# Both low halves of every weight block on DVE in the projection of a hybrid encoder layer

## The chip, the cores and the metric

One Trainium2 chip, all 8 cores. Each core computes 64 of the 512 tokens of the output. The time is the device time of the slowest core in microseconds.

## The reference

One layer over x of 512 tokens x 2048. Shapes: one input projection of 2048 x 4608 columns (8 query heads, 2 key and 2 value heads of 128, and three Hyena projections of 1024), an output projection of 2048 x 2048, 16384 experts.

```python
h = layer_norm(x, ln0_g, ln0_b)
proj = h @ w_in[l]                       # q | k | v | hyena (v, x1, x2)
attn = windowed_gqa(q, k, v, rel_bias, sink[l])
kf = implicit_filters_fft(...)
hyo = hyena(hy, conv_w[l], conv_b[l], kf, hy_bias[l])   # short conv, then x2*(h2*(x1*(h1*v)))
mix = group_rms_norm(jnp.concatenate([attn, hyo], -1), mix_norm_g[l])
mix = mix @ w_out[l]
h = layer_norm(alpha * h + mix, ln1_g[l], ln1_b[l])
ffn = peer(h, peer_wq[l], peer_subkeys[l], peer_u[l], peer_v[l])
h = layer_norm(alpha * h + ffn, ln2_g[l], ln2_b[l])
```

`peer` picks 16 experts for each of 8 heads per token by product keys, gathers their rows of `peer_u` and `peer_v`, and sums.

## The kernel before

The work comes in three stages, each a block of its own in which every engine runs a list of instructions written out by hand, held together by semaphores; a stage starts when all engines have left the one before it.

The opening stage (up to 147 us) normalises x, builds the Hyena filters' spectra, and writes the normalised rows as two parts, `xs` (in the trace `h0T_split`): a high part rounded for the fast matmul type (fp32r), and a low part, the rest.

The projection stage (147 to 437 us) multiplies by the weights. These come as 44 blocks (`block_order`), each of 128 partitions x 2048, in two pieces of 1024, 88 pieces in all. Block 2k of the first eight is a key or value block (`kv`), block 2k+1 a query block (`q`). Blocks 8 to 15 are `hy` and `q` in turn, 16 to 31 `hy` and `x2` in turn, and 32 to 43 come in threes, `hy`, `out`, `out`: 32, 35, 38 and 41 are `hy`. A `kv` or `hy` block is wide: 48 matmuls over 320 or 512 columns; the others have 8 or 12 matmuls.

A piece takes this path (`WeightSplit`, lines 108 to 151). SyncE loads it into one of RAW = 4 places of `raw` (`raw_weights`), once the low half of the piece four before it has been made (`load`). ScalarE writes its high half, `high` (L140), into one of SLOTS = 3 places of `split` (`in_w_split`), once PE is done with the block three before it. Then `low` (L146) subtracts: raw minus high gives the low half. PE waits for both low halves of its block, each counted by a semaphore of its own (`lo_ready[0]` for even pieces, `lo_ready[1]` for odd ones). Before the change, POOL makes the low half of the even piece of each block, and DVE that of the odd one. The low halves of blocks 0 and 1 are made in the opening stage in the same way, and the change leaves these alone.

DVE has other work in the projection, in order with its low halves: `prepare` (tables, once, after the low halves of block 2), `side_taps` after each `hy` block (seven instructions, L1022 to L1031, on the columns that ScalarE has scaled at L1112; their last, L1031, is an addition over 16 elements per partition), the softmax of the attention (`scores`), the attention's norm after block 30, and the side convolution of x2, `x2_convolution` (L1036 to L1045), after block 35. After block i, DVE makes the low half for block i + 3. POOL has in the projection stage only a copy of the core's own tokens at its start, and then its low halves.

The last stage (from 437 us) does the long convolutions, the output projection, the norm, and, from about 620 us, the experts with their gathers.

Of the kernel before, what the change touches and what calls it, by code (L numbers as in the profile page):

```python
# [48 lines left out]
SLOTS = 3  # L49
# [679 lines left out]
def block_order():  # L729

    order = []
    for n in range(2 * NKV):
        order += [("kv", n), ("q", n)]
    for n in range(4):
        order += [("hy", n), ("q", 4 + n)]
    for n in range(4, 12):
        order += [("hy", n), ("x2", n - 4)]
    for n in range(4):  # L740
        order += [("hy", 12 + n), ("out", 2 * n), ("out", 2 * n + 1)]
    return order
# [22 lines left out]
def projection_stage(nc, at, w, xs, own, mixT, consts, bias, bias_landed, a, v_tok, x1_tok, x2,  # L765
# [7 lines left out]
    with Scope(nc, at) as s, Scope(nc, hidden_at) as dead, Scope(nc, bias_at) as after_bias, \  # L773
# [72 lines left out]
        ORDER, TASKS = block_order(), projection_tasks()  # L846
        own_seg = OWN_AT // SEG

        def big_index(kind, i):
            return i if kind == "kv" else 2 * NKV + i  # L850
# [138 lines left out]
        @block.vector  # L989
        def _(dve):  # L990
            links = Chain(dve, chain)

            def prepare():
                dve.wait_ge(tables, 16 * N_TABLES)
                dve.wait_ge(bias_landed, 32)

                gates, gate_bias = taps[:, HC:3 * HC, :], tap_bias[:, HC:3 * HC]
                norms = rcol[:, :, :].rearrange("p o c -> p (o c)")
                dve.tensor_tensor(gate_bias, gate_bias, norms, ALU.mult)
                links.link(dve.tensor_tensor(gates, gates, norms.unsqueeze(2).to_broadcast([P, 2 * HC, 3]), ALU.mult))  # L1000

                seams = seam[:, :].unsqueeze(1)
                NS = NSEG - 1
                dve.tensor_tensor(edge_taps[:, :, :, 0], taps[:, 0:NC, 0:1].to_broadcast([P, NC, NSEG]),
                                  seams.to_broadcast([P, NC, NSEG]), ALU.mult)
                dve.tensor_tensor(edge_taps[:, :, 0:NS, 1], taps[:, 0:NC, 2:3].to_broadcast([P, NC, NS]),
                                  seams[:, :, 1:NSEG].to_broadcast([P, NC, NS]), ALU.mult)
                dve.tensor_tensor(edge_taps[:, :, NS, 1], taps[:, 0:NC, 2], seam[:, 0:1].to_broadcast([P, NC]), ALU.mult)

                dve.tensor_tensor(bias[:, :, :], bias[:, :, :],  # L1010
                                  key_mask[:, :].unsqueeze(1).to_broadcast([P, PAIRS_Q, WIN]), ALU.add
                                  ).then_inc(tables_ready, 1)
                dve.wait_ge(tables_ready, 1)

            def side_taps(b, j):

                src, dst = segments(acc[:, b % BANKS, :]), segments(conv[:, j % RING, :])
                NS = NSEG - 1
                if j >= 1:
                    dve.wait_ge(done, j)  # L1020
                dve.wait_ge(centre, j + 1)
                dve.tensor_tensor(edges[:, 1:NSEG, 0], edge_taps[:, j, 1:NSEG, 0], src[:, 0:NS, SEG - 1], ALU.mult)  # L1022
                dve.tensor_tensor(edges[:, 0:1, 0], edge_taps[:, j, 0:1, 0], src[:, NS:NSEG, SEG - 1], ALU.mult)
                dve.tensor_tensor(edges[:, 0:NS, 1], edge_taps[:, j, 0:NS, 1], src[:, 1:NSEG, 0], ALU.mult)
                dve.tensor_tensor(edges[:, NS:NSEG, 1], edge_taps[:, j, NS:NSEG, 1], src[:, 0:1, 0], ALU.mult)
                links.link(dve.scalar_tensor_tensor(dst[:, :, 1:SEG], src[:, :, 0:SEG - 1], taps[:, j, 0:1],
                                                    dst[:, :, 1:SEG], ALU.mult, ALU.add))
                links.link(dve.scalar_tensor_tensor(dst[:, :, 0:SEG - 1], src[:, :, 1:SEG], taps[:, j, 2:3],
                                                    dst[:, :, 0:SEG - 1], ALU.mult, ALU.add))
                ends = dst[:, :, 0:SEG:SEG - 1]  # L1030
                dve.tensor_tensor(ends, ends, edges[:, :, :], ALU.add).then_inc(done, 1)  # L1031

            def x2_convolution():

                w2 = taps[:, NC:3 * HC, :]
                dve.tensor_scalar(x2_raw[:, :, 0], x2_raw[:, :, 0], seam[:, own_seg:own_seg + 1], None, ALU.mult)  # L1036
                dve.tensor_scalar(x2_raw[:, :, SIDE - 1], x2_raw[:, :, SIDE - 1], seam[:, own_seg + 1:own_seg + 2],
                                  None, ALU.mult)
                links.link(dve.tensor_tensor(x2[:, :, :], x2_raw[:, :, 1:1 + OWN],
                                             w2[:, :, 1:2].to_broadcast([P, HC, OWN]), ALU.mult))  # L1040
                for x in (0, 2):
                    links.link(dve.tensor_tensor(side[:, :, :], x2_raw[:, :, x:x + OWN],
                                                 w2[:, :, x:x + 1].to_broadcast([P, HC, OWN]), ALU.mult))
                    links.link(dve.tensor_tensor(x2[:, :, :], x2[:, :, :], side[:, :, :], ALU.add))
                dve.tensor_tensor(x2[:, :, :], x2[:, :, :],  # L1045
                                  tap_bias[:, NC:3 * HC].unsqueeze(2).to_broadcast([P, HC, OWN]), ALU.add)


            for n in range(2, SLOTS):
                w.low(dve, 2 * n + 1)  # L1050
            prepare()
            for task, i in TASKS:
                if task == "block":
                    kind, n = ORDER[i]
                    if kind == "hy":
                        side_taps(big_index(kind, n), n)
                    w.low(dve, 2 * (i + SLOTS) + 1)
                elif task == "values":
                    dve.wait_ge(v_turned, 1)
                    for b in range(2):  # L1060
                        dve.wait_ge(g_stored[b], 16 * UNITS)
                    for g, bank in enumerate((T_ps, S_ps)):
                        dve.tensor_copy(vtok[:, g, 0:2, :].rearrange("p x c -> p (x c)"), bank[:, 0:2 * P])
                        last = dve.tensor_copy(vtok[0:OWN, g, 2, :], bank[0:OWN, 2 * P:3 * P])
                    last.then_inc(v_ready, 1)
                elif task == "scores":
                    dve.wait_ge(scored, i + 1)
                    dve.scalar_tensor_tensor(sc[:, :], S_ps[:, 0:WIN], SCALE, bias[:, i, :], ALU.mult,
                                             ALU.add).then_inc(scores_read, 1)
                    dve.wait_ge(scores_read, i + 1)  # L1070
                    links.link(dve.tensor_reduce(m[:, :], sc[:, :], AX_X, ALU.max))
                    dve.tensor_scalar(nm[:, :], m[:, :], sink_sb[:, i:i + 1], -1.0, ALU.max,
                                      ALU.mult).then_inc(max_ready, 1)
                    dve.wait_ge(exps, i + 1)
                    links.link(dve.tensor_tensor(den[:, :], den[:, :], es[:, :], ALU.add))
                    links.link(dve.reciprocal(rden[:, :], den[:, :]))
                    dve.tensor_scalar(prob[:, :], prob[:, :], rden[:, :], None, ALU.mult).then_inc(prob_ready, 1)
                elif task == "attn_norm":
                    attn = mixT[:, 0:NQ, :]
                    norm.set_eps(dve)  # L1080
                    norm.normalise(dve, links.link, attn, 0)
                    dve.tensor_tensor(attn, attn, gain[:, 0:NQ].unsqueeze(2).to_broadcast([P, NQ, OWN]), ALU.mult
                                      ).then_inc(attn_normed, 1)
                    dve.wait_ge(attn_hi, 1)
                    dve.tensor_tensor(mixA[:, :, 1, :], attn, mixA[:, :, 0, :].bitcast(F32), ALU.subtract
                                      ).then_inc(attn_ready, 1)
                elif task == "x2_side" and i == 1:
                    dve.wait_ge(x2_kept, 2)
                    x2_convolution()

        @block.gpsimd
        def _(pool):
            for h in range(2):
                pool.tensor_copy(own[:, :, h, :], xs[:, h, :, OWN_AT:OWN_AT + OWN].bitcast(F32)).then_inc(own_ready, 1)
            for n in range(2, len(ORDER)):
                w.low(pool, 2 * n)

        @block.scalar
        def _(act):
# [1159 lines left out]
```

## Time and profile before

| | |
|---|---|
| time, median of 3 runs | 1062.81 us (1059.28 to 1081.14) |
| time of the profiled execution | 1058.81 us |
| span of its slowest core (6) | 1057.1 us |
| PE busy | 604.1 us (57%) |
| DVE busy | 738.0 us (70%), 914 instructions |
| ACT busy | 251.2 us (24%) |
| POOL busy | 552.0 us (52%), 287 instructions |
| L146 on POOL | 44 instructions, 112.5 us |
| L146 on DVE | 44 instructions, 85.5 us |
| read from HBM | 233.19 MB |

The span goes from the first to the last instruction of a core. PE is TensorE's matmuls, DVE VectorE, ACT ScalarE, POOL GpSimd. A busy time includes the time in which an instruction that has started is held up. All rows are those of core 6, times count from the start of its span.

### The profile page before, as it was taken

To read this page: it belongs to the slowest core of one execution; us is meant where nothing else is said; L and a number is where in the kernel's file an instruction comes from. 1 tells how busy PE (TensorE), PEld (TensorE's weight loads), DVE (VectorE), ACT (ScalarE), POOL (GpSimd) and SP (SyncE) were. 2 spreads that over 40 slices of the span, in tenths; PEclk is the share of its full clock that TensorE was granted. 3 is DMA by queue.
4 is the path that set the end of the run, shared out by engine and by line. 5 is a ranking of instruction groups with operands and counts; after the bars stand their busy time and mean duration, and the time that the engine had idled before them with its cause. 6 is when DMAs were issued, how large, how long until landed. Compare 5 with 4: busy or idle time off the path is not lost.

```text
span 1057.1 us, 9135 instructions; the slowest of 8 cores (1040.6 to 1057.1 us)
## 1 busy us (share of the span) xinstructions
PE 604.1 (57%) x2570; PEld 441.5 (42%) x2570; DVE 738.0 (70%) x914; ACT 251.2 (24%) x398; POOL 552.0 (52%) x287
## 2 busy tenths in 40 slices
PE   2999888999999988998797789100000000000004
PEld 0676678888787766777652543000000000000002
DVE  5788835565455458399965855978888777777777
ACT  1567614344334345210010410210101000000001
POOL 2355445433233235176632608585858777787831
PEclk9999989999999999998899899655555555555557
DMA  8547356644445355464247959999999999999992
GB/s 207 130 137 208 124 155 203 202 153 134 132 142 166 124 166 161 160 238 159 82 156 216 343 203 312 317 334 337 334 346 332 336 348 333 331 351 341 336 354 100
DMA packets 50085, 244.27 MB, mean 231 GB/s; under 512 B 6441, under 2 KB 11881, under 8 KB 29108
## 3 DMA queue, kind: packets, MB, share of 16 engines
q0 software_dynamic: 18432, 134.23, 37.2%
q1 hardware_dynamic: 31604, 109.47, 32.7%
q8 instruction: 21, 0.34, 0.1%
q14 instruction: 28, 0.23, 0.1%
HBM read 233.19 MB, written 10.49 MB: 231 GB/s over the span
## 4 chain that ended last, share of the span: by engine, by line
DMA 21%; DVE 13%; issue 9%; POOL 7%; PE 7%; ACT 1%; DVEq 0%; SPq 0%; POOLq 0%; ACTq 0%
DMA norm_bias<-peer_v,picks 7%; DMA expert_rows_idft<-peer_u,picks 2%; DMA expert_rows_x<-peer_u,picks 2%; POOL expert_rows_w_out L1778 2%; DMA expert_rows_idft<-peer_v,picks 2%; DMA h_own<-peer_v,picks 2%; PE mixing_acc L1242 2%; DMA norm_gain<-peer_u,picks 2%; DMA expert_rows_w_out<-peer_u,picks 2%; DVE products L1279 2%; PE mixing_acc L1253 2%; DVE expert_sums L1815 2%; DVE real_part L1279 1%; POOL expert_rows_x L1778 1%; DMA norm_bias<-ln_b 1%
## 5 line engine op out<-in xcount | busy, mean ns | idle before, releaser
L244 PE MATMUL mixing_acc<-ones_sb 128*128 128x128 f32 x72 | 11.9, 339 | 363.1 <-DVE expert_sums L1815 363.1
L146 POOL TENSOR_TENSOR in_w_split<-raw_weights,in_w_split 128x1024 fp32r<-128x1024 f32 x44 | 112.5, 2561 | 170.3 <-ACT in_w_split L140 170.3
L244 PEld LDWEIGHTS mixing_acc<-ones_sb 128*128 128x128 f32 x72 | 11.5, 251 | 363.9 <-issue 363.8
L892 PE MATMUL in_acc<-h0T_split,in_w_split 128*128 128x512 f32 (+1 forms) x320 | 120.9, 378 | 8.9 <-DVE in_w_split L146 5.3
L894 PE MATMUL in_acc<-h0T_split,in_w_split 128*128 128x512 f32 (+1 forms) x320 | 120.3, 376 | 0.0
L893 PE MATMUL in_acc<-h0T_split,in_w_split 128*128 128x512 f32 (+1 forms) x320 | 120.3, 376 | 0.0
L146 DVE TENSOR_TENSOR in_w_split<-raw_weights,in_w_split 128x1024 fp32r<-128x1024 f32 x44 | 85.5, 1947 | 46.9 <-ACT in_w_split L140 46.7
L140 ACT ACTIVATE in_w_split<-raw_weights 128x1024 fp32r<-128x1024 f32 x88 | 89.2, 1052 | 26.0 <-DMA raw_weights<-w_in 23.9
L892 PEld LDWEIGHTS in_acc<-h0T_split,in_w_split 128*128 128x128 f32 x320 | 60.9, 190 | 21.7 <-issue 11.2
L525 PE MATMUL filter_spectrum_acc<-taps_sum_difference,filter_dft 128*128 128x256 f32 x256 | 64.8, 403 | 2.8 <-DVE spectrum_piece L625 2.7
L893 PEld LDWEIGHTS in_acc<-h0T_split,in_w_split 128*128 128x128 f32 x320 | 61.0, 191 | 10.0
L894 PEld LDWEIGHTS in_acc<-h0T_split,in_w_split 128*128 128x128 f32 x320 | 60.8, 190 | 10.0
L1242 PE MATMUL mixing_acc<-v_tok,dft 128*128 128x256 f32 x256 | 58.7, 388 | 1.4 <-PEq L773 1.4
L1297 POOL TENSOR_TENSOR products<-products,imaginary_part 128x512 f32<-128x512 f32 x15 | 26.7, 1782 | 62.3 <-DVE products L1279 62.3
L1815 DVE SCALAR_TENSOR_TENSOR expert_sums<-expert_rows_w_out,expert_weights,expert_sums 128x2048 f32<-128x2048 f32 x21 | 49.4, 2353 | 13.0 <-DMA expert_rows_w_out<-peer_v,picks 12.7
L1778 POOL DMA_INDIRECT expert_rows_w_out<-peer_u,picks x21 | 48.4, 2303 | 17.9 <-DVE picks L1723 9.7
L1778 POOL DMA_INDIRECT expert_rows_w_out<-peer_v,picks x21 | 51.5, 2452 | 10.1 <-issue 5.8
L1788 DVE SCALAR_TENSOR_TENSOR expert_rows_w_out<-expert_rows_w_out,h 128x2048 f32<-128x2048 f32 x21 | 47.9, 2294 | 10.9 <-DMA expert_rows_w_out<-peer_u,picks 10.5
L525 PEld LDWEIGHTS filter_spectrum_acc<-taps_sum_difference,filter_dft 128*128 128x128 f32 x256 | 48.8, 199 | 13.3 <-issue 7.3
L1242 PEld LDWEIGHTS mixing_acc<-v_tok,dft 128*128 128x128 f32 x256 | 49.5, 195 | 9.8 <-issue 2.8
L1022 DVE TENSOR_TENSOR edges<-edge_taps,in_acc 128x7 f32<-128x7 f32 x16 | 2.6, 163 | 70.7 <-ACT conv L1112 70.7
L1778 POOL DMA_INDIRECT expert_rows_x<-peer_u,picks x15 | 31.8, 2122 | 35.6 <-issue 35.6
(304 smaller groups left out, 1535.3 us busy)
## 6 DMA issues: line engine op xcount, KB each, us to landing
raw_weights<-w_in SPq DMA_DIRECT2D x88, 512.0 KB, 4.9
spectra<-spectrum_piece SPq DMA_DIRECT2D x16, 512.0 KB, 3.3
filter_spectrum<-spectra SPq DMA_DIRECT2D x16, 512.0 KB, 3.4
h<-x SPq DMA_DIRECT2D x4, 1024.0 KB, 13.6
w_out_rows<-w_out SPq DMA_DIRECT2D x4, 1024.0 KB, 5.6
wq_in_Y<-peer_wq SPq DMA_DIRECT2D x4, 1024.0 KB, 15.1
wq_in_w_out<-peer_wq SPq DMA_DIRECT2D x4, 1024.0 KB, 8.9
w_pairs<-f_w SPq DMA_DIRECT2D x8, 256.0 KB, 7.9
```

The source lines that it names most:

```text
L140: act.activation(self.part(i, 0), self.raw[:, i % RAW, :], ACT.Copy).then_inc(self.hi_ready, 1)
L146: engine.tensor_tensor(self.part(i, 1), self.raw[:, i % RAW, :], self.part(i, 0).bitcast(F32), ALU.subtract).then_inc(self.lo_ready[i % 2], 1)
L525: mm = pe.matmul(piece_ps[:, i % 2, par, part * UNIT:(part + 1) * UNIT], dft[:, 2 * par + x, at:at + P], sums[:, u % 2, part, 2 * par + x, :],
L892: pe.matmul(out, hi, xs[:, 0, k, 0:cols], start=k == 0, stop=False)
L893: pe.matmul(out, hi, xs[:, 1, k, 0:cols], start=False, stop=False)
L894: mm = pe.matmul(out, lo, xs[:, 0, k, 0:cols], start=False, stop=k == KC - 1)
L1242: mm = pe.matmul(out[:, q, :], self.dft[:, 2 * par + x, part * 2 * P + j * P:part * 2 * P + (j + 1) * P], self.z_tok[:, 2 * par + x, self. ...
L1279: last = dve.tensor_tensor(out, F[:, u, :, :], G[:, g, :, :], ALU.mult)
L1297: engine.tensor_tensor(im, im, self.im_part[:, m % 4, :, :], ALU.add).then_inc(self.im_ready, 1)
L1778: pool.indirect_dma_start(self.place(n)[:, :], None, table, bass.IndirectOffsetOnAxis(self.routing.picks[:, k:k + 1], 0)).then_inc(self.la ...
L1788: dve.scalar_tensor_tensor(row, row, 1.0, self.h1[:, :], ALU.mult, ALU.mult, accum_out=self.dots[:, n:n + 1]).then_inc(self.used, 1)
L1815: dve.scalar_tensor_tensor(sums, self.place(n)[:, at], weight, sums, ALU.mult, ALU.add).then_inc(self.used if n < self.LAST - 1 else self. ...
```

## The change

In the projection stage DVE makes both low halves of each block, the even piece's ahead of the odd one's, at the places in its list where it made the odd one; POOL makes none. Semaphores, loads and high halves stay as they are. The subtraction is the same instruction.

```diff
--- before.py
+++ after.py
@@ -1047,6 +1047,7 @@
 
 
             for n in range(2, SLOTS):
+                w.low(dve, 2 * n)
                 w.low(dve, 2 * n + 1)
             prepare()
             for task, i in TASKS:
@@ -1054,6 +1055,7 @@
                     kind, n = ORDER[i]
                     if kind == "hy":
                         side_taps(big_index(kind, n), n)
+                    w.low(dve, 2 * (i + SLOTS))
                     w.low(dve, 2 * (i + SLOTS) + 1)
                 elif task == "values":
                     dve.wait_ge(v_turned, 1)
@@ -1092,8 +1094,6 @@
         def _(pool):
             for h in range(2):
                 pool.tensor_copy(own[:, :, h, :], xs[:, h, :, OWN_AT:OWN_AT + OWN].bitcast(F32)).then_inc(own_ready, 1)
-            for n in range(2, len(ORDER)):
-                w.low(pool, 2 * n)
 
         @block.scalar
         def _(act):
```

## Rows read from the trace of the kernel before

**Rows 1.** Spans of the cores and mean granted clock of TensorE.

```profile
core 6: 1057.1 us, clock 0.804
```

**Rows 2.** Windows: start:end, length, busy us per engine, clock, DMA share, GB/s.

```profile
200.00:240.00 40.00, 40.00 (x186) 33.27 (x185) 23.98 (x37) 15.71 (x22) 15.63 (x6) 1.00 0.49 159
168.00:171.00 3.00, 2.53 (x8) 1.65 (x7) 2.15 (x1) 1.06 (x1) 1.35 (x2) 0.51 0.90 283
620.00:1057.00 437.00, 55.23 (x176) 22.21 (x174) 338.42 (x351) 24.74 (x37) 291.37 (x130) 0.57 0.93 318
```

**Rows 3.** PE's timeline: start, length, instruction, [idle before, released by].

```profile
166.98 0.47 PE L914 MATMUL own_acc<-in_w_split,own_split 128*128 128x512 f32 x1 [2.22 <-DVE in_w_split L146]
...
170.30 0.61 PE L892 MATMUL in_acc<-h0T_split,in_w_split 128*128 128x320 f32 x1 [0.47 <-DVE in_w_split L146]
...
380.47 0.47 PE L914 MATMUL own_acc<-in_w_split,attn_split 128*128 128x512 f32 x1 [2.06 <-DVE in_w_split L146]
...
383.99 0.47 PE L892 MATMUL in_acc<-h0T_split,in_w_split 128*128 128x512 f32 x1 [1.42 <-DVE in_w_split L146]
...
401.10 0.47 PE L892 MATMUL in_acc<-h0T_split,in_w_split 128*128 128x512 f32 x1 [1.41 <-DVE in_w_split L146]
...
418.50 0.47 PE L892 MATMUL in_acc<-h0T_split,in_w_split 128*128 128x512 f32 x1 [2.02 <-DVE in_w_split L146]
```

**Rows 4.** The low halves' line, 147 to 445 us: duration ns min/median/max.

```profile
L146 POOL TENSOR_TENSOR in_w_split<-raw_weights,in_w_split x42: 2379/2410/3374, 152.3 to 423.2; 128x1024 fp32r<-128x1024 f32 x42
L146 DVE TENSOR_TENSOR in_w_split<-raw_weights,in_w_split x42: 1209/2260/3397, 153.2 to 424.4; 128x1024 fp32r<-128x1024 f32 x42
```

**Rows 5.** Timelines of POOL, then DVE, from 396 to 401 us.

```profile
397.19 2.40 POOL L146 TENSOR_TENSOR in_w_split<-raw_weights,in_w_split 128x1024 fp32r<-128x1024 f32 x1 [5.41 <-ACT in_w_split L140]
...
396.20 0.16 DVE L1022 TENSOR_TENSOR edges<-edge_taps,in_acc 128x7 f32<-128x7 f32 x1 [3.34 <-ACT conv L1112]
...
398.17 1.47 DVE L1031 TENSOR_TENSOR conv<-conv,edges 128x16 f32<-128x16 f32 x1
399.54 1.21 DVE L146 TENSOR_TENSOR in_w_split<-raw_weights,in_w_split 128x1024 fp32r<-128x1024 f32 x1
```

**Rows 6.** The last instruction of the side taps: duration ns min/median/max.

```profile
L1031 DVE TENSOR_TENSOR conv<-conv,edges x16: 187/1470/1484, 202.7 to 432.6; 128x16 f32<-128x16 f32 x16
```

**Rows 7.** Timelines of ACT, POOL and DVE around 164 us.

```profile
162.17 3.89 ACT L140 ACTIVATE in_w_split<-raw_weights 128x1024 fp32r<-128x1024 f32 x4
...
163.37 5.71 POOL L146 TENSOR_TENSOR in_w_split<-raw_weights,in_w_split 128x1024 fp32r<-128x1024 f32 x2 [8.70 <-ACT in_w_split L140]
...
164.27 5.88 DVE L146 TENSOR_TENSOR in_w_split<-raw_weights,in_w_split 128x1024 fp32r<-128x1024 f32 x2 [2.87 <-ACT in_w_split L140]
```

**Rows 8.** Timelines of POOL, DVE and ACT from 399 to 416 us.

```profile
399.85 3.16 POOL L146 TENSOR_TENSOR in_w_split<-raw_weights,in_w_split 128x1024 fp32r<-128x1024 f32 x1 [0.26 <-ACT in_w_split L140]
...
400.68 2.36 DVE L1036 TENSOR_SCALAR x_raw<-x_raw,seam 128x8 f32<-128x8 f32 x1
...
407.05 2.70 DVE L1045 TENSOR_TENSOR x<-x,tap_bias 128x512 f32<-128x512 f32 x1
409.68 2.35 DVE L146 TENSOR_TENSOR in_w_split<-raw_weights,in_w_split 128x1024 fp32r<-128x1024 f32 x2
...
415.86 1.06 ACT L140 ACTIVATE in_w_split<-raw_weights 128x1024 fp32r<-128x1024 f32 x1 [1.71 <-DMA raw_weights<-w_in]
```

**Rows 9.** DMA issues from 120 to 445 us: KB each, median us to landing.

```profile
raw_weights<-w_in SPq DMA_DIRECT2D x84, 512.0 KB, 4.8
```

**Rows 10.** Timelines of ACT, POOL and DVE around 377 us.

```profile
375.38 2.00 ACT L140 ACTIVATE in_w_split<-raw_weights 128x1024 fp32r<-128x1024 f32 x2
377.27 0.77 ACT L1112 ACTIVATE conv<-in_acc,tap_bias,taps 128x512 f32<-128x512 f32 x1
...
376.86 5.71 POOL L146 TENSOR_TENSOR in_w_split<-raw_weights,in_w_split 128x1024 fp32r<-128x1024 f32 x2 [11.37 <-ACT in_w_split L140]
...
377.48 2.84 DVE L146 TENSOR_TENSOR in_w_split<-raw_weights,in_w_split 128x1024 fp32r<-128x1024 f32 x1 [2.17 <-ACT in_w_split L140]
```

## The prediction

> **What bounds the kernel now.** I read the spans of the cores first: the slowest is core 6 with 1057.1 us [rows 1], and all that follows is read on it. Then the windows [rows 2]. From 200 to 240 us, inside the projection, PE is busy for 40.00 of 40 us at a granted clock of 1.00, DVE for 23.98, POOL for 15.63, with the DMA engines at 0.49: PE bounds the middle of the projection, and neither engine that makes low halves is near its limit. From 620 us to the end the DMA engines are busy for 0.93 of the time: the gathers of the experts' rows bound that stage, and the change touches nothing there. Each stage starts after the one before it, so a microsecond won or lost in the projection moves the end by one, and it can be won only where PE stands idle.
>
> So the third view is PE's own timeline in the projection, where the reader looks for the brackets [rows 3]. PE waits for a low half six times: 2.22 us ahead of block 3 (the second query block), 0.47 ahead of block 4, 2.06 ahead of block 34, 1.42 ahead of block 35, 1.41 ahead of block 38 and 2.02 ahead of block 41. That is 9.6 us, and no change to the low halves alone can give more than this, but for the clock (below). The releaser is DVE each time. That DVE comes last doesn't yet say that it is the slow one, so I look at what DVE's instruction itself waits for.
>
> **The price of one low half.** The 42 that POOL makes take 2.41 us each in the median; the 42 of DVE range from 1.21 to 3.40 with a median of 2.26 [rows 4]. The spread has one reason that can be read in the timeline. At 396 us POOL's instruction runs from 397.19 to 399.59; DVE's L1031, an addition over 16 elements, starts at 398.17 and ends at 399.64, when POOL ends [rows 5]. The same line takes 0.19 us at its shortest and 1.47 in the median [rows 6]. At 164 us POOL starts two and DVE two, and together they last until 170.15 [rows 7]: 2 x 2.4 + 2 x 1.2 = 7.2 us from 163.37 would be 170.6. The two engines take turns and never overlap on these operands. The counterexample to "DVE's own price is 2.26" stands at 409.68: two low halves in 2.35 us with POOL idle, 1.18 each [rows 8]. So a block's pair costs 2.4 + 1.2 = 3.6 us of turns now and 2.4 on DVE alone. I take 1.2.
>
> The Trainium skill bears on this (page "SBUF — State Buffer", section "Who interferes with whom"): a DVE instruction with two inputs in SBUF and a GpSimd instruction that reads SBUF exclude each other for a whole instruction. If that rule held and nothing else, a DVE pair would cost 2.4 us; if the median of the rows were DVE's own speed, 4.5. The trace agrees with the rule at 398.17 to 399.64.
>
> **Part 1, POOL's 42 instructions go** [rows 4]. 42 x 2.41, and more for those that wait, is some 106 us of POOL, which is off the path: worth nothing in itself. POOL issues no DMA here, and has nothing behind them until the next stage.
>
> **Part 2, DVE gets 42 more.** 42 x 1.2 = 50 us more work. Against it stand the waits for POOL that go: its own 42 fall from a median of 2.26 to 1.21 (some -40 us), L1031 from 1.47 to 0.19 in most of 16 places (-18). DVE's total stays about where it is or falls a little. What counts is the instant at which the second low half of a block is done, place by place:
>
> Blocks 3 and 4 [rows 3, 7]. ACT makes four high halves from 162.17, 0.97 apart; the first ends at 163.2. Now the turns are POOL, DVE, POOL, DVE, and PE starts block 3 at 166.98 and block 4 at 170.30. With DVE alone: 163.35, 164.55, 165.75, 166.9, 168.1. Block 3 starts at 165.8 (-1.2). It takes (170.30 - 0.47) - 166.98 = 2.85 us, so it ends at 168.65, when block 4's low halves are done: **block 4 starts 1.65 us earlier**. The loads of the next pieces follow the low halves that free their places (4.8 us to land [rows 9]), and these come 1 to 2 us earlier too, so supply moves with PE and the gain stays.
>
> The middle, 200 to 360 us: PE is full [rows 2], and whatever DVE does in time is hidden under 11 us of matmuls for each wide block: 0.
>
> Block 34 [rows 3, 10]. The first high half is ready near 376.5, the second near 377.4; POOL's takes 376.86 to 379.2, DVE's ends at 380.32, PE starts at 380.47. Alone DVE ends the second at 378.9, and PE starts at 379.0 (-1.4). But block 35 needs DVE's side taps of block 32 in between (their input is ready at 378.04): 378.9 + 2.2 = 381.1, two low halves to 383.5, PE at 383.7 against 383.99. Most of the gain is given back: **-0.3** net.
>
> Block 38 [rows 3, 5]. This is the pattern that the change doesn't help. Counted from 396.20, where the side taps start: now they end at +3.44, held by POOL in their last instruction, and one low half ends at +4.55. Afterwards the side taps end at +2.15 and two low halves end at +4.5. PE starts at 401.10 or 0.05 earlier: **0**. A saved wait is replaced by the work itself.
>
> Block 41 [rows 3, 8]. Its second high half waits for a piece whose load is issued when DVE's low half of 409.68 is done; ACT starts it at 415.86, and PE starts at 418.50, 0.65 later than in the pattern of block 38. In the new order this place is freed earlier, since the side convolution, 9.0 us from 400.68 to 409.68, no longer waits for POOL: its first instruction over 8 elements takes 2.36 us and its last over 512 takes 2.70, each some 2 us too long, so some 5 us are left. Then the pattern of block 38 holds here too: **-0.45**. The reverse cost: the piece ahead of it was freed by POOL at 403.0 beside that convolution, and will be freed by DVE behind it, near 407 (400.7 + 5 + 1.2). With 4.8 us to land it arrives at 411.7; ACT wants it at 415.86 - 1.71 - 1.05 = 413.1. Cover 1.4 us; if it fails, block 41 is late by the excess.
>
> Sum: 1.65 + 0.3 + 0 + 0.45 = **2.4 us less**. The profiled execution's own time was 1058.81 us, the median of the runs 1062.81 with a spread from 1059.28 to 1081.14. 1058.81 - 2.4 = 1056.4; 1062.81 - 2.4 = 1060.4; I give the middle, 1058.4.
>
> **The rivals.** (a) The clock pays too. After the wait of 2.22 us the granted clock is 0.51 from 168 to 171 us [rows 2], its lower level of 1.2 GHz: block 3 takes 2.85 us where block 34, at full clock, takes 383.99 - 1.42 - 380.47 = 2.10. With a gap of about 1.1 us left the clock may hold, which gives 0.75 us in block 3, of which 0.4 reaches block 4, and some 0.5 in its first matmuls. If beyond that all six waits vanish, the gain is 9.6 + 1.2 = 10.8, and the time 1060.8 - 10.8 = 1050.0. Against: after 2.06 and 1.42 us the clock stayed, so it isn't tied to such gaps alone; and the pattern of block 38 stands in the way.
>
> By the Trainium skill (page "TensorE: Matmul & The Clock Gate", section "What's actually happening") the gate closes for want of activity and opens again after sustained work. With the clock part alone the sum would be an estimated 3.3 us instead of 2.4.
>
> (b) Slower: DVE becomes the last. The point of decision is the pattern of block 38: 2.15 + 2x = 4.55 gives x = 1.20 us for a low half, just what I assume. If x were the 2.26 of the median, block 4 would be late by 2.2 us (163.35 + 4 x 2.26 = 172.4), block 35 by 4.0 (side taps end at 383.2, low halves at 387.7), block 38 by 2.1 and block 41 by 1.7: 10 us. Against the middle of the two times, 1060.8, that is 1070.8, and against the profiled execution's own time 1068.8. For it: the median and the lack of slack; against it: 2.35 for two at 409.68 [rows 8], and any excess is paid at four places only.
>
> (c) Nothing comes out: the early gain is swallowed, since the next pieces don't land earlier or the start is set by other cores' traffic. Then 1060.8.
>
> **How the numbers follow.** Forecast 0.70 (1055 to 1063, by the spread of the runs), (a) 0.12, (b) 0.08, (c) 0.10. Range 1050 to 1069: the lower end is (a), the upper is (b) against the profiled execution's own time. 2% is 21 us, about what a measurement of this kernel can tell from no change; no case reaches it. So 0.96 for within 2%, 0.02 on either side for what I haven't seen.
>
> **What would show it.** In the trace after: POOL without L146 from 147 us on; DVE's L146 at 1.2 us in every one of 84, L1031 at 0.19; PE's wait ahead of block 3 near 1.1 us, none ahead of block 4; about 0.7 ahead of 34 and 2.6 ahead of 35; 1.4 ahead of 38 and of 41. Wrong it is if L146 on DVE stays above 1.3, or if new waits of ACT for pieces appear ahead of block 41 or in the first eight blocks.

## The result

The changed kernel takes 1055.64 us in the median of 7 runs (1053.22 to 1057.24), the kernel before 1062.40 in the median of 7 (1059.28 to 1081.14). The ratio is 0.9948, with a 95% interval of 0.9932 to 0.9963: 5.5 us less, about half a per cent. Ratios, their intervals and the means over executions given below leave out executions in a slower state, in which the cores of a die show a lower granted clock, such as that of 1081.14 us. The forecast was 1058.4 and 2.4 us less. So the direction and the range held, and the size of the gain is more than twice the sum. Where the other 3 us are from is what most of the experiments are about.

The span of the slowest core of the profiled execution, now core 4 [rows 1], and the totals of the page: POOL fell from 552.0 to 443.3 us, DVE from 738.0 to 732.3 although it makes 42 instructions more.

```profile
core 4: 1055.3 us, clock 0.803
...
PE 603.3 (57%) x2570; PEld 441.3 (42%) x2570; DVE 732.3 (69%) x956; ACT 251.2 (24%) x398; POOL 443.3 (42%) x245
```

The low halves' line and the last instruction of the side taps [rows 4, 6], in ns at least, in the median and at most:

```profile
L146 DVE TENSOR_TENSOR in_w_split<-raw_weights,in_w_split x84: 1203/1222/1228, 150.2 to 424.9; 128x1024 fp32r<-128x1024 f32 x84
...
L1031 DVE TENSOR_TENSOR conv<-conv,edges x16: 185/188/190, 202.8 to 432.9; 128x16 f32<-128x16 f32 x16
```

The spread is gone from both. All 84 low halves take 1.20 to 1.23 us, and the addition over 16 elements never more than 0.19, where it took 1.47 in the median. Both instructions read two operands in SBUF, and with POOL's low halves gone neither is held up any more. In its totals DVE gets 50 us of work and gives back as much in waits.

PE's waits in the projection, as rows 3 have them, on core 4:

```profile
166.40 0.76 PE L914 MATMUL own_acc<-in_w_split,own_split 128*128 128x512 f32 x1 [4.15 <-DVE in_w_split L146]
...
378.94 0.47 PE L914 MATMUL own_acc<-in_w_split,attn_split 128*128 128x512 f32 x1 [0.49 <-DVE in_w_split L146]
...
383.39 0.47 PE L892 MATMUL in_acc<-h0T_split,in_w_split 128*128 128x512 f32 x1 [2.35 <-DVE in_w_split L146]
...
401.87 0.47 PE L892 MATMUL in_acc<-h0T_split,in_w_split 128*128 128x512 f32 x1 [1.20 <-DVE in_w_split L146]
...
418.76 0.47 PE L892 MATMUL in_acc<-h0T_split,in_w_split 128*128 128x512 f32 x1 [1.51 <-DVE in_w_split L146]
```

Read them against the forecast: ahead of block 34 0.49 us (0.7 was forecast), of 35 2.35 (2.6), of 38 1.20 (1.4), of 41 1.51 (1.4), none ahead of block 4. The first one is off: 4.15 us ahead of block 3, where 1.1 was forecast. DVE's timeline says why:

```profile
159.61 0.18 DVE L999 TENSOR_TENSOR tap_bias<-tap_bias,filter_rnorms 128x16 f32<-128x16 f32 x1 [7.05 <-DMA group_gain<-mix_g]
...
163.90 1.22 DVE L146 TENSOR_TENSOR in_w_split<-raw_weights,in_w_split 128x1024 fp32r<-128x1024 f32 x1 [1.92 <-ACT in_w_split L140]
```

DVE waited 7.05 us for the last of the tables to land, and ACT, which waits for DVE's tables ahead of its first result, was held as well. This landing comes 3.1 to 8.3 us after its issue, by core, 5.4 in the mean; before it was 3.1 to 5.5 us, 4.7 in the mean. The change may have a part in that, which no run isolates: DVE is done with the low halves of block 2 sooner, so SyncE issues the next pieces' loads 0.1 us behind the last table's, where it was 0.9 us before (means of the cores), and they may hold up the tables.

The same stretch by windows (start:end, length, busy us of PE, PEld, DVE, ACT and POOL, granted clock, DMA share, GB/s):

```profile
166.00:170.00 4.00, 3.60 (x9) 2.86 (x10) 2.53 (x3) 0.95 (x2) 0.00 (x0) 0.50 0.75 201
379.00:383.30 4.30, 2.04 (x8) 1.34 (x8) 3.93 (x7) 2.24 (x3) 0.00 (x0) 1.00 0.81 244
383.30:388.00 4.70, 4.61 (x13) 3.70 (x14) 2.45 (x2) 2.06 (x4) 0.00 (x0) 0.64 0.72 207
388.00:392.00 4.00, 4.00 (x19) 3.28 (x18) 2.45 (x2) 1.75 (x2) 0.00 (x0) 1.00 0.99 308
```

Behind the wait of 4.15 us the granted clock is 0.50, its lower level of 1.2 GHz, and behind that of 2.35 ahead of block 35 it is 0.64 over 4.7 us. From the scaling of block 32 to that of block 35 it takes 19.1 us on seven cores, where the clock fell, and 17.5 on core 2, where it did not; before it was 18.0 to 18.2 on seven cores and 20.2 on core 1. That doesn't mean that the clock held before. It did on cores 0, 3, 4 and 6; behind the wait ahead of block 34, which is 2.05 to 2.07 us on every core, it fell on cores 1, 2, 5 and 7. Core 5 of the kernel before, PE's first matmul of block 34 and the window that it begins:

```profile
380.23 0.77 PE L914 MATMUL own_acc<-in_w_split,attn_split 128*128 128x512 f32 x1 [2.06 <-DVE in_w_split L146]
...
380.20:384.00 3.80, 3.77 (x9) 2.77 (x10) 3.08 (x7) 1.00 (x1) 2.12 (x1) 0.55 0.85 275
```

There it cost little, since the short block 34 took up the time for which PE waits ahead of block 35 otherwise; only on core 1, where the lower clock reached into block 35 (0.56 over the 5.2 us from 383.8), did it cost 2.2 us.

Last, a place that no row of before in the prediction shows: the first gather of the experts' stage. In the kernel before, core 6, DVE, then POOL, then what the DMA queues carried between the two:

```profile
628.25 0.18 DVE L1723 SCALAR_TENSOR_TENSOR picks<-picked_rows 128x16 uint32<-128x16 f32 x1
...
633.08 1.12 POOL L1778 DMA_INDIRECT expert_rows_x<-peer_u,picks  x1 [31.31 <-issue]
...
DMA packets 1, 0.01 MB, mean 2 GB/s; under 512 B 0, under 2 KB 0, under 8 KB 0
...
q14 instruction: 1, 0.01, 0.6%
```

And in the changed kernel, core 4:

```profile
628.75 0.18 DVE L1723 SCALAR_TENSOR_TENSOR picks<-picked_rows 128x16 uint32<-128x16 f32 x1
...
629.84 1.12 POOL L1778 DMA_INDIRECT expert_rows_x<-peer_u,picks  x1 [27.99 <-DVE picks L1723]
```

Before, the picks that the gather needs are ready at 628.4, and it starts 4.7 us later. The profile puts 31.31 us of POOL's idle time down to "issue", nothing that it can see. In these 4.7 us the 16 DMA engines carry a single packet, of instructions, 2.5 us into the wait by the window's own slices. In the changed kernel the gather starts 0.9 us after the picks are ready, is released by them, and no such packet is there. All eight cores agree (from the start of the instruction that writes the picks to the first gather, us):

| core | 0 | 1 | 2 | 3 | 4 | 5 | 6 | 7 |
|---|---|---|---|---|---|---|---|---|
| before | 4.8 | 4.5 | 3.2 | 4.2 | 4.4 | 4.8 | 4.8 | 4.7 |
| changed | 1.1 | 1.1 | 1.1 | 1.1 | 1.1 | 1.1 | 1.1 | 1.1 |

The means are 4.4 and 1.1, 3.3 us apart: about what the sum lacks. But this pair of profiles doesn't show that the difference reaches the end: in the mean of the cores the first gather starts at 625.0 us and not at 629.1, and from there to the end it takes 423.7 us against 421.6. Whether it does is a question for experiments.

### The profile page after: what moved, and what is told of

It is laid out like the page before. It is cut to its first block, busy times and chain, and to the rows that moved or that the text cites. A ratio compares the mean times of both kernels' runs of the same rounds, so it can differ in the third digit from the quotient of the medians.

```text
span 1055.3 us, 9135 instructions; the slowest of 8 cores (1039.8 to 1055.3 us)
## 1 busy us (share of the span) xinstructions
PE 603.3 (57%) x2570; PEld 441.3 (42%) x2570; DVE 732.3 (69%) x956; ACT 251.2 (24%) x398; POOL 443.3 (42%) x245
## 4 chain that ended last, share of the span: by engine, by line
DMA 17%; DVE 13%; POOL 10%; issue 10%; PE 7%; ACT 1%; DVEq 0%; ACTq 0%; POOLq 0%
DMA expert_rows_w_out<-peer_u,picks 4%; POOL expert_rows_w_out L1778 3%; DMA expert_rows_idft<-peer_v,picks 2%; DMA expert_rows_idft<-peer_u,picks 2%; DMA expert_rows_w_out<-peer_v,picks 2%; DMA expert_rows_x<-peer_v,picks 2%; DMA expert_rows_x<-peer_u,picks 2%; PE mixing_acc L1242 2%; POOL expert_rows_x L1778 2%; DMA norm_gain<-peer_u,picks 2%; DVE products L1279 2%; PE mixing_acc L1253 2%; DVE expert_sums L1815 2%; PE mixing_acc L1343 1%; DVE real_part L1279 1%
## 5 line engine op out<-in xcount | busy, mean ns | idle before, releaser
L146 DVE TENSOR_TENSOR in_w_split<-raw_weights,in_w_split 128x1024 fp32r<-128x1024 f32 x86 | 101.7, 1221 | 32.1 <-ACT in_w_split L140 32.0
L1778 POOL DMA_INDIRECT expert_rows_w_out<-peer_v,picks x21 | 54.5, 2595 | 6.4 <-issue 6.4
L1778 POOL DMA_INDIRECT expert_rows_w_out<-peer_u,picks x21 | 44.2, 2105 | 25.3 <-DVE expert_rows_w_out L1788 10.7
L1788 DVE SCALAR_TENSOR_TENSOR expert_rows_x<-expert_rows_x,h 128x2048 f32<-128x2048 f32 x15 | 34.1, 2289 | 13.9 <-DMA expert_rows_x<-peer_u,picks 13.9
```

The source lines that it names most:

```text
L146: engine.tensor_tensor(self.part(i, 1), self.raw[:, i % RAW, :], self.part(i, 0).bitcast(F32), ALU.subtract).then_inc(self.lo_ready[i % 2], 1)
L1778: pool.indirect_dma_start(self.place(n)[:, :], None, table, bass.IndirectOffsetOnAxis(self.routing.picks[:, k:k + 1], 0)).then_inc(self.la ...
L1788: dve.scalar_tensor_tensor(row, row, 1.0, self.h1[:, :], ALU.mult, ALU.mult, accum_out=self.dots[:, n:n + 1]).then_inc(self.used, 1)
```

## The experiments

Ratios are to the kernel before, run on the same chip in the same rounds, with 95% intervals. The kernels ran in three groups, each beside the kernel before: 1 to 4, 5 to 8, 9 and 10.

**1. The length of POOL's list, put back.** On top of the changed kernel:

```diff
+            for n in range(2, len(ORDER)):
+                pool.wait_ge(w.hi_ready, 2 * n + 1)
+                pool.memset(spare[:, n:n + 1], 0.0)
```

> The changed kernel, in which POOL runs 42 tiny instructions (one column set to zero) in place of its 42 low halves, each behind the same wait, so that its list of instructions is as long as before the change. Nothing is left out of the computation. In the traces the first gather starts 4.7 us after the picks on most cores before (3.2 to 4.8), with one packet of instructions on the DMA in between on every core, and 1.1 us after them in the changed kernel, with no such packet. Theory F (POOL's next instructions are fetched at a fixed place of its list, and the place fell into that wait): the wait is back at 4 to 5 us with its packet, DVE's L146 stays at 1.22 us, and the time is 1055.6 + 3.5 = 1059. Rival S (the gather comes sooner because POOL did no long work or because the stage begins earlier): 1.1 us and 1055.6.

Measured: 0.9979 (0.9936 to 1.0023), so alone not told from the kernel before. The trace is plain: 3.3 to 4.8 us from the picks to the first gather, with its packet of instructions, on all eight cores. For a size I ran it again beside the changed kernel (5 and 6).

**2. The kernel before, shifted by 16 instructions.**

```diff
+            for n in range(16):
+                pool.memset(spare[:, n:n + 1], 0.0)
             for n in range(2, len(ORDER)):
                 w.low(pool, 2 * n)
```

> The kernel before the change, with 16 tiny instructions more on POOL at the start of the projection stage and nothing else changed. Theory F: the place of the fetch moves 16 instructions up in the list, out of the wait for the picks; the first gather starts 1.1 us after the picks, the projection is as before, and the time is 1062.4 - 3.5 = 1059. Rival S, by which POOL's low halves themselves are to blame: 4.7 us and 1062.4.

Measured: 0.9969 (0.9929 to 1.001). The gather, core 5, whose picks start at 628.9:

```profile
630.00 1.12 POOL L1781 DMA_INDIRECT expert_rows_x<-peer_u,picks  x1 [26.59 <-DVE picks L1726]
```

1.1 us on all eight cores, with POOL making all its low halves. The mechanism is as theory F has it, and rival S falls; by its ratio the time is not told from no change.

**5 and 6. Changed kernel and filler side by side.**

> The changed kernel once more, so that it stands beside the others on one chip. Nothing is left out. By both theories the ratio to the kernel before is 0.995 (0.9948 so far), the first gather starts 1.1 us after the picks on all eight cores. Theory F says that 3.5 us of the 5.5 are the fetch, so that the kernel with the filler in the same call is 3.5 us slower (0.998); if the whole gain came from the projection, the two are equal.

> The changed kernel with 42 tiny instructions on POOL in place of its low halves, again, beside the changed kernel. Theory F: 3.5 us slower than it, ratio to the kernel before 0.998, and 3.3 to 4.8 us from the picks to the first gather with one packet of instructions in between. If the price of the fetch is hidden later by the gathers: less than 2 us apart.

Measured: the changed kernel 0.9952 (0.9935 to 0.9969), the filler 0.9980 (0.9964 to 0.9997). They differ by 0.0028, 3.0 us, and the filler is still 2.1 us faster than the kernel before. In the filler, core 1, the picks, the gather, and the queues between them:

```profile
628.75 0.18 DVE L1727 SCALAR_TENSOR_TENSOR picks<-picked_rows 128x16 uint32<-128x16 f32 x1
...
633.51 1.12 POOL L1782 DMA_INDIRECT expert_rows_x<-peer_u,picks  x1 [31.25 <-issue]
...
DMA packets 1, 0.01 MB, mean 2 GB/s; under 512 B 0, under 2 KB 0, under 8 KB 0
...
q14 instruction: 1, 0.01, 0.4%
```

The same picture as before the change, by instructions that do nothing. On the eight cores it takes 3.2 to 4.8 us, 3.9 in the mean. So the 5 us come in two parts: some 3 from where POOL's list was, some 2 from the projection. The intervals of the two ratios overlap at their ends (0.9964 and 0.9969), so the split is known to about 1.5 us.

**9. The shifted kernel again.**

> The kernel before the change with 16 tiny instructions more on POOL, once more: its ratio of 0.9969 came with an interval of 0.9929 to 1.001 and is told from none so far. Theory F: the changed kernel and its filler stood 3 us apart, so here too 3 us less than the kernel before, ratio 0.997, with 1.1 us from the picks to the first gather on all eight cores, while the projection is as before. If the fetch has no price in the end: 1.000.

Measured: 0.9994 (0.9952 to 1.0037), in a group that was slower and spread more (the kernel before: 1068.30 us in the median). 1.1 us on all eight cores again; the ratio is told from neither 1.000 nor 0.997.

The time of an execution is that of its slowest core, and which one that is changes. The spans of all eight cores are on record for every execution, and their mean varies less from one to the next. By how much it is shorter than that of the kernel before in the same group (us, 95% interval, executions taken as independent):

| run | less | executions |
|---|---|---|
| 5, changed | 5.0 ± 1.2 | 4 against 13 |
| 6, filler | 2.3 ± 1.0 | 8 against 13 |
| 1, filler | 2.9 ± 1.7 | 10 against 24 |
| 2, shifted | 3.4 ± 1.7 | 10 against 24 |
| 9, shifted | 3.1 ± 1.5 | 12 against 15 |

Between 5 and 6 it is 2.6 ± 1.3 us. So the shift alone, with POOL's low halves left as they are, is worth some 3 us twice over, and the projection alone (the fillers) some 2.5: together the 5 us of the change. Fillers and shifted kernels carry the same spare tile, so its place in SBUF is not what decides. In the traces the late gather with its packet is there on every core in three kernels (before, 1 and 6) and on none in the other nine profiles. That the packet holds POOL's instructions is inferred from this; the profile names no engine for queue q14.

**3. The low halves ahead of the side taps.** The pattern of block 38, where the side taps took the place of POOL's turn, can be gone round:

```diff
+                    w.low(dve, 2 * (i + SLOTS))
+                    w.low(dve, 2 * (i + SLOTS) + 1)
                     if kind == "hy":
                         side_taps(big_index(kind, n), n)
-                    w.low(dve, 2 * (i + SLOTS))
-                    w.low(dve, 2 * (i + SLOTS) + 1)
```

> The changed kernel, in which DVE makes the two low halves of block i + 3 ahead of the side taps of block i instead of behind them. By the pattern of block 38 the second low half then ends 1.2 us after the second high half, 3.3 us after the scaled columns are ready and not 4.5. PE's waits: ahead of block 35 from 2.35 to 0.6 us, ahead of block 38 from 1.2 to 0.1, ahead of block 41 from 1.5 to 0.4; and the clock has no reason to fall behind block 35, which costs 1.6 us on three of the eight cores. Theory P (PE's waits in the projection pass to the end one for one): 4 to 5 us less, 1051. Rival B (the gathers are bound by the memory that all cores share, and give part of it back): 1053.5 with a gather stage that is 2 us longer. Rival L (late side taps hold up the accumulators or the transposes): PE waits for conv's transposes, and nothing is won.

Measured: 0.9919 (0.9878 to 0.9960). Core 6, DVE and PE:

```profile
376.19 2.36 DVE L146 TENSOR_TENSOR in_w_split<-raw_weights,in_w_split 128x1024 fp32r<-128x1024 f32 x2 [1.22 <-ACT in_w_split L140]
378.75 2.36 DVE L146 TENSOR_TENSOR in_w_split<-raw_weights,in_w_split 128x1024 fp32r<-128x1024 f32 x2 [0.20 <-ACT in_w_split L140]
381.03 0.15 DVE L1022 TENSOR_TENSOR edges<-edge_taps,in_acc 128x7 f32<-128x7 f32 x1
...
381.36 0.47 PE L892 MATMUL in_acc<-h0T_split,in_w_split 128*128 128x512 f32 x1 [0.56 <-DVE in_w_split L146]
...
413.44 0.47 PE L892 MATMUL in_acc<-h0T_split,in_w_split 128*128 128x512 f32 x1 [0.95 <-DVE in_w_split L146]
```

The wait ahead of block 35 is 0.56 us, that ahead of 38 is gone, and 0.95 is left ahead of 41, on the other cores 1.2 to 2.3, where 0.4 was expected. Ahead of block 34 it grew from 0.5 to 1.3 us. The clock stays up behind block 35 on all eight cores. (It costs 1.6 us in the changed kernel on seven of eight cores, and not on three, as the expectation has it.) From the scaling of block 8 to that of block 41 core 6 needs 226.1 us and core 7 226.8; the changed kernel needs 228.6 without the fall of the clock and 230.2 with it. That is 1.8 to 4.1 us, less than the 4 to 5 expected. The ratio's interval holds theory P and rival B both, and the gather stage is as in the changed kernel (423.8 us against 423.7); no wait for transposes appears, so rival L falls.

**4. ACT's high halves ahead of its scaling, in addition.**

```diff
                     act.wait_ge(w.block_done, i + 1)
+                    if kind == "hy":
+                        w.high(act, i + SLOTS)
...
-                    w.high(act, i + SLOTS)
+                    if kind != "hy":
+                        w.high(act, i + SLOTS)
```

> As the kernel with the low halves ahead of the side taps, and ACT in addition makes the two high halves of block i + 3 ahead of the scaling of block i's columns when that is a wide hy block (0.78 us). Theory P: the low halves come 0.7 us sooner, but only 0.1 to 0.6 us of waiting is left ahead of blocks 35, 38 and 41, so 0.5 to 1 us beyond it: 1050.5. Rival L: the scaling comes 2 us later and with it side taps and transposes, PE waits for them instead, and the time is 1052 or more.

Measured: 0.9894 (0.9843 to 0.9944), which overlaps the one before. PE waits 0.27 us ahead of block 35, but 1.05 (core 3) to 3.40 us (core 5) ahead of block 41; on core 5 ACT waited 3.66 us for the piece to land. What 4 gives over 3 isn't settled.

**7. The tables late.** The wait of 4.15 us ahead of block 3, taken by itself, on top of the changed kernel:

```diff
-            prepare()
...
                     w.low(dve, 2 * (i + SLOTS) + 1)
+                    if i == 5:
+                        prepare()
...
-            act.wait_ge(tables_ready, 1)
...
+                    if i == 8:
+                        act.wait_ge(tables_ready, 1)
```

> The changed kernel, in which DVE prepares the tables behind the low halves that follow block 5, and not ahead of those of block 3, and ACT waits for them at block 8 and not ahead of block 0's result. In the changed kernel the gap of PE ahead of block 3 goes with the landing of the tables and is between 0 and 4.2 us by core (3.5 and 4.2 on the two cores that end last). Theory T (this landing, not the low halves, sets the start of block 3): no wait ahead of blocks 3 and 4 on any core, 47 to 49 us from PE's first block to the scaling of block 8 on every core against 47.8 to 55.3 now, and 3 to 4 us less than the changed kernel, ratio 0.991. Rival (four places for pieces, each some 6 us to land, are the next limit): the gap only moves to blocks 6 and 8, and less than 1.5 us is won.

Measured: 0.9909 (0.9893 to 0.9925), 0.0043 or 4.6 us less than the changed kernel beside it. From PE's first block to the scaling of block 8 it takes 46.7 to 48.3 us on the eight cores (47.8 to 55.3 in the changed kernel's first profile). The rival with four places for pieces falls: from 150 to 300 us seven cores have no wait of PE for a low half at all, and core 2 has one of 0.5 us.

**8. All three edits.**

> The tables late, the low halves ahead of the side taps and ACT's high halves ahead of the scaling, all together. Theory P (each wait of PE that goes passes to the end): 0.9894 for the latter two, less 3 to 4 us of the first: 0.986, 1047.5. Rival B (the gathers, which all cores share, give it back, and what is left is their stage of 422 us): no better than 0.989, with the gather stage longer by what the projection is shorter.

Measured: 0.9893 (0.9877 to 0.9909), 1.7 us less than 7; I had expected 4 to 5. The reason given for such an outcome, that the gathers give it back, is wrong: from the first gather to the end it takes 422.5, 422.3, 422.8 and 422.2 us in the mean of the cores in runs 5 to 8. One reason is in PE's timeline, core 1:

```profile
410.69 0.76 PE L892 MATMUL in_acc<-h0T_split,in_w_split 128*128 128x512 f32 x1 [2.73 <-DVE in_w_split L146]
```

PE waits 2.73 us ahead of block 41 and runs on at the lower clock (0.76 us for the first matmul where it is 0.47 otherwise). This is the cost that the prediction named in reverse: a piece whose place is now freed by DVE behind its side convolution, and not by POOL beside it. The wait there is 1.0 to 2.7 us by core. The other reason is at the start of the stage and no edit made it: PE's first block takes 7.1 us on six cores of run 7, but 8.6 or more on six of run 8, with granted clocks of 1.00 and 0.80 from 144 to 150 us (core 1 of each). That is 0.9 us in the mean of the cores, in one execution of each.

**10. The side convolution behind the last low half.**

```diff
+                    if i == 40:
+                        dve.wait_ge(x2_kept, 2)
+                        x2_convolution()
...
-                elif task == "x2_side" and i == 1:
-                    dve.wait_ge(x2_kept, 2)
-                    x2_convolution()
```

> The kernel with all three edits, in which DVE in addition makes the side convolution of x2 behind the low halves that follow block 40 and not behind those that follow block 35. With all three edits PE still waits 2.4 to 2.7 us ahead of block 41 on the two cores that end last, since the place of the piece ahead is freed behind that convolution of 5 us. Theory Q (the order of DVE's list holds back the load): this wait falls below 0.5 us and the time by 2 us, ratio 0.9875. Rival B (what the projection gives is lost in the gathers): the wait goes, and the ratio stays at 0.989. Rival M (the load takes as long as it takes): the wait stays.

Measured: 0.9844 (0.9785 to 0.9904), with the same wide spread as run 9: the interval holds theory Q's 0.9875 and rival B's 0.989. PE's waits from 150 us to the start of the next stage, core 7:

```profile
375.41 0.47 PE L914 MATMUL own_acc<-in_w_split,attn_split 128*128 128x512 f32 x1 [0.82 <-DVE in_w_split L146]
...
377.79 0.47 PE L892 MATMUL in_acc<-h0T_split,in_w_split 128*128 128x512 f32 x1 [0.28 <-DVE in_w_split L146]
...
425.06 0.72 PE L976 MATMUL conv_turned<-ident_sb,conv 128*128 128x128 f32 x4 [0.85 <-ACT x_tok L1167]
...
427.21 12.97 PE L1247 MATMUL mixing_acc<-v_tok,dft 128*128 128x256 f32 x59 [1.43 <-PEq L773]
```

Of the waits for low halves, those ahead of blocks 34 and 35 are left, 0.8 and 0.3 us on every core; that ahead of block 41 is gone. From PE's first block to the start of the long convolutions it takes 279.2 us in the mean of the cores, against 282.0 in run 8, 284.6 in 7, 288.2 in 5 and 289.4 before. The gather stage is 428.4 us long here and 428.0 in run 9 of the same group: nothing is given back. This version takes 1050.28 us in the median, the kernel before 1068.30 beside it; it wasn't run beside the changed kernel.

## Why the prediction was right, and where it was not

**The price of a low half and the turns of DVE and POOL.** Right: 1.22 us each, and L1031 at 0.19. Rival (b), DVE at 2.26 us on its own, is refuted by all 84. The Trainium skill's rule (page "SBUF — State Buffer", section "Who interferes with whom") names this case: a DVE instruction with two SBUF inputs contends with a POOL instruction that reads SBUF. The trace agrees: with POOL's reads gone, each of the 84 took 1.20 to 1.23 us, where 42 beside POOL took 2.26 in the median.

**Blocks 3 and 4.** The mechanism is right, the size holds on no core. From the start of the tables' preparation to PE's start of block 4 it took 11.3 us before on all eight cores. In the changed kernel it takes 9.06 on five: 2.2 us less, not 1.65, since block 3's own 2.85 us, which I left in the path, were the slow clock, as rival (a) said. It takes 9.3 on core 0, and 10.35 on cores 3 and 4, the two that end last, where the clock fell behind waits of 3.51 and 4.15 us: 0.9 us less there. And the whole counts from the landing of the tables, which the prediction doesn't have in its path. It came later than before (0.7 us in the mean, 3 us on the slowest core, counted from PE's first block), so that in the mean from PE's first block to the scaling of block 8 went from 51.8 to 51.1 us only.

**Blocks 34 to 41.** Each wait came out within 0.25 us of its forecast. Pattern of block 38: 0 was forecast, 0.2 came. Block 41: the convolution takes 5 us as forecast, and the cover of 1.4 us held, with 1.51 us of wait left and not 1.4. (The 0.45 us of the sum doesn't follow from the 0.65 beside it, while the wait of 1.4 does; 0.51 came. That the term came out near is luck.) What I missed is the clock behind block 35: the gap of 2.35 us costs 1.6 us more on seven of eight cores in this profile, and on five of eight in run 5. It takes back what the other blocks give: from the scaling of block 8 to the next stage it is 237.6 us before and 237.5 after, in the mean of the cores, and 236.1 on the one core where the clock held. That rival (a) could turn round, with the clock as a cost, I had not considered. Its argument that the clock stayed after waits of 2.06 us holds for core 6; on four other cores of the same profile it fell there.

**The middle.** Right: the eleven intervals between scalings from block 8 to block 30 are the same within 0.02 us on cores 6 (before) and 4 (after).

**The step that failed** is the sentence that the gathers' stage is one in which "the change touches nothing", with its companion in part 1, that POOL's instructions are "worth nothing in itself". They are worth nothing as work, but they are 42 entries in a list that is fetched piece by piece (q14 of the profile's page: 28 packets of 8 KB), and by runs 1, 2, 6 and 9 the number of entries decides where a fetch falls. Before, one fell behind POOL's wait for the picks, where it can't be hidden: POOL's next work is what everybody waits for. The missing term is 3.0 us (5 against 6), 3.1 and 3.4 by the shift alone, and it isn't a property of the change, but of the number of instructions ahead of one wait.

The sum of 2.4 us for the projection stands beside 2.1 measured by the filler (experiment 6, 0.3 to 3.8 by its interval). That it is so near is in part luck: the early term was too small on five cores and too large on the two that end last, and the clock behind block 35 was missed. From PE's first block to the long convolutions the profiles have 289.4 us before, and 288.7 in the changed kernel, 288.2 in run 5, 289.4 in 1 and 287.3 in 6, in the mean of the cores: 0 to 2.1 us less by execution.

The Trainium skill says (page "Runtime: NRT & Kernel Launch", section "Instruction fetch mechanics") that an engine's instructions stream in over a DMA queue of its own, and that crossing a block's boundary is mostly hidden. Here it was not, at one place: that start was 2.1 to 3.7 us later by core, 3.3 in the mean.

**Rival (c)**, that nothing comes out, is refuted by the interval. Its mechanism had a part, though: most of the early gain was swallowed, by the tables' landing. **Rival (a)** had a part: the clock in block 3.

Open: how far ahead of need a fetch is started, and so how many instructions of shift are enough (16 and 42 were tried, to either side). The slow landing of the tables on some cores was gone round, not explained. Nor is it known what decides between the two levels of the clock behind waits of the same length, and in PE's first block.

## What to carry to other kernels

Price a removed instruction twice: as work, and as a place in its engine's list; when a stage that you didn't touch moves by a few us on all cores, look for idle time put down to "issue" with a lone packet of instructions inside it. Two engines that take turns on a shared path gain nothing from sharing a job: 2.4 + 1.2 us in turns became 2.4 on one. And where an in-order engine makes what PE needs next, put that ahead of what PE needs later; here that order, with the tables late, was worth more than the change itself (run 8: 0.9893, against 0.9952 for the change beside it).

## What was not expected of the hardware

- The clock fell behind a PE gap of 2.35 us on seven of eight cores and not on the eighth, in one execution of one program; before, it held behind 2.06 and 1.42 us on core 6 [rows 3] and fell behind 2.22 us [rows 2, 3], and behind the wait ahead of block 34, 2.05 to 2.07 us on all eight cores, it fell on four of them and held on the other four.
- A fetch of 8 KB of instructions left POOL idle for some 3.3 us longer though the DMA engines were otherwise idle: its packet moved some 2.5 us after the picks were ready, and the gather began 2 us after that (core 6).
- An instruction of DVE over 8 elements with one tensor operand and a column of scalars, L1036, took 2.36 us beside POOL [rows 8] and 0.23 us in the changed kernel.
